# Sine products of the rotary step moved ahead of two evictions, and weight loads that no longer wait for gate stores

## The chip, the cores and the metric

The kernel runs on one core of a Trainium2 chip, as one program. The metric is the device time of one execution in microseconds (us). The core has five engines that work side by side: TensorE (PE, matmuls), VectorE (DVE), ScalarE (ACT), GpSimd (POOL) and SyncE (SP, which here only issues DMAs). Each runs its own list of instructions in order and meets the others at semaphores. Everything is float32.

## The reference

Two layers of an encoder are applied to two request groups, 256 and 512 tokens (6 tiles of 128), width 1024. What the change touches is in the mixer:

```python
h = rms_norm(x, norm_mix_g[l])
u = h @ w_in                                   # one projection for four mixers
qd = axial_rope(rms_norm(qd, att_q_norm_g))    # mixer D: 4 query and 2 key heads of 64
kd = axial_rope(rms_norm(kd, att_k_norm_g))
# rope(x) = x * cos + swapped_halves(x) * sin
g = sigmoid(h @ w_gate + b_gate)               # 4 branches x 1024 columns
x = x + (sum_b g_b * (branch_b @ w_branch_b)) @ w_out
x = x + hierarchical_moe(rms_norm(x))          # 16 experts, top 2
```

## The kernel before

**Weights in chunks.** The mixer's weights come in 14 chunks of 2 MB, through the two halves of the tile `ring`: at, cv, gate0 to gate2, ml, na, mo, nv, gate3 to gate7. SyncE loads chunk c into half c % 2 as soon as the last product of chunk c-2 is done (L1268), with `load_chunk` (L671). In layer 0 each of the first eight such loads is followed on the same queue by two transfers of 3 MB that initialise the expert rows (L1276). Ahead of the load that follows a gate chunk, SyncE waits as well until all stores of that chunk's gates have landed (L1269 to L1272).

**Products.** A chunk of cv, gate, ml or na has two groups, and a group is 7 products (r = 0 to 6) of four matmuls each (L732), 2.7 us a product (a Strassen-like scheme: sums of halves instead of 8 products). Products go in turn to two PSUM banks. Product i may start when what stood in its bank, product i-2's result, has been evicted (`proj_ev`, L723). ScalarE evicts r = 0, 2, 3 and 6, VectorE r = 1, 4 and 5 (L1032); GpSimd forms differences of the weights in place (L1233, L1234, L1240, L1242).

**Gates.** A group's two gate rows are built in `gbuf`, two slots. ScalarE applies tanh and stores each slot (384 KB) to DRAM (`store`, L913): slot (g+1) % 2 first, while product r = 6 is being finished, then the other. VectorE's eviction at r = 1 of the next group writes the slot that was stored first, and its eviction at r = 4 the other; each waits for that slot's store (`gate_out`, L1027). Later the gates are read back by `load_gates` (L676), 1.5 MB at a time; its first call follows the last product of gate6 with no wait for gate6's own stores.

**Rotary step.** `rope(dve, done, part, piece)` (L561) treats half of the tiles. Piece 0 squares and sums; piece 1 scales by the reciprocal root (L574) and by the gains (L575); piece 2 forms four products with the sine (L580); the last piece multiplies by the cosine (L582) and adds (L583). Half 0 runs in the layer's head, half 1 among the cv products, where the order is written out by `schedule`: piece 1 after product i = 1, pieces 2 and 3 after product i = 5. TensorE turns q and k to columns (L804) after products 3, 5, 7, 9, 11 and 13; the turns of half 1 are the ones after 9, 11 and 13.

**After that** come attention D with the convolution (L1054, on VectorE) spread over gate products, the ml and na chunks, attention A (L1067, L1070, L1077), and the mLSTM steps: scores on TensorE (L831), which wait until VectorE has finished the heads (L1160 to L1169, `mlh_done`). `tail` holds the branch products, the output projection and the experts.

Of the kernel before, what the change touches and what calls it, by code (L numbers as in the profile page):

```python
# [109 lines left out]
def schedule():  # L110
# [4 lines left out]
    def add(kind, *key):  # L115
        i = count.get(kind, 0)
        count[kind] = i + 1
        at[(kind, *key)] = i
        steps.append((kind, i, key))
# [48 lines left out]
    for i in range(2 * PRODUCTS):  # L168
        product("cv", i // PRODUCTS, i % PRODUCTS)
        if i in (1, 5):  # L170
            add("rope", 1, 1 + i // 5)
        if i == 5:
            add("rope", 1, 3)
        if i in (3, 5, 7, 9, 11, 13):
            add("turn", "qk", (i - 3) // 2)
    add("glu")
# [73 lines left out]
def program(nc, x_prompt, x_sample, wd, wb, we, wr, pp_in, rows_in, gain_in, bias_in, ffn_in, consts_in, gate_dram, blocks, x_dram, y_prompt, y_sample):  # L250
# [13 lines left out]
    with ctx:  # L264
# [143 lines left out]
        gate_out = [sem("gate_out0"), sem("gate_out1")]  # L408
# [152 lines left out]
        def rope(dve, done, part, piece):  # L561
            h4 = lambda a: a.rearrange("p t (h d) -> p t h d", d=HD)
            n = T // 2
            tiles = slice(part * n, (part + 1) * n)
            qk, tmp, cols = atr[:, tiles, 0:384], rope_tmp[:, tiles, :], slice(18 + 18 * part, 36 + 18 * part)
            if piece == 0:
                evicted(dve, at[("proj", "at", part * n + n - 1)])
                done(tt(tmp, qk, qk, ALU.mult))
                done(reduce_(msq[:, cols].rearrange("p (t h) -> p t h", t=n), h4(tmp), AX.X, ALU.add))
                done(ts_(msq[:, cols], msq[:, cols], 1.0 / HD, EPS, ALU.mult, ALU.add), mix_var)  # L570
            elif piece == 1:
                dve.wait_ge(mix_rs, 1 + part)
                r = rstd[:, cols].rearrange("p (t h) -> p t h", t=n).unsqueeze(3).to_broadcast([P, n, 6, HD])
                done(tt(h4(qk), h4(qk), r, ALU.mult))  # L574
                done(tt(qk, qk, rows[:, R_ATT:R_ATT + 384].unsqueeze(1).to_broadcast([P, n, 384]), ALU.mult))  # L575
            elif piece == 2:
                for a in range(4):
                    o, other = 16 * a, 16 * (a ^ 1)
                    s = sin[:, tiles, o:o + 16].unsqueeze(2).to_broadcast([P, n, 6, 16])
                    done(tt(h4(tmp)[:, :, :, o:o + 16], h4(qk)[:, :, :, other:other + 16], s, ALU.mult))  # L580
            else:
                done(tt(h4(qk), h4(qk), cos[:, tiles, :].unsqueeze(2).to_broadcast([P, n, 6, HD]), ALU.mult))  # L582
                done(tt(qk, qk, tmp, ALU.add), rope_done)  # L583

        def head_vector(dve, layer):
            done = Tally(dve, v_head)

            def combine(t):
                dve.wait_ge(gathered[t], 16 * TOP * layer)
                for c in range(TOP):  # L590
                    done(stt(x[:, t, :], y_back(t, c), w_top[c][:, t:t + 1], x[:, t, :], ALU.mult, ALU.add),  # L591
                         x_new if c == TOP - 1 else None)

            def variance(t):
                dve.wait_ge(h_sq, t + 1)  # L595
                ts_(msq[:, 8 + t:9 + t], msq[:, t:t + 1], 1.0 / D, EPS, ALU.mult, ALU.add).then_inc(h_var, 1)  # L596

            def scale(t):
                dve.wait_ge(h_rs, t + 1)
                if t == 0:  # L600
                    dve.wait_ge(gain_row_in, 16 * (layer + 1))
                if t >= 2 and layer < L:
                    dve.wait_ge(ht_mm, t - 1)
                to = h_flat[:, t, :] if layer == L else hb[:, t % 2, :]
                done(stt(to, x[:, t, :], rstd[:, t:t + 1], gain, ALU.mult, ALU.mult), h_done)  # L605

            if layer == 0:
                for t in range(T - 1):
                    variance(t)
                    scale(t)  # L610
            else:
                combine(0)
                variance(0)
                scale(0)
                combine(1)
                variance(1)
                for t in range(2, T):
                    combine(t)
                    scale(t - 1)
                    if t < T - 1:  # L620
                        variance(t)
            if layer == L:
                variance(T - 1)
                scale(T - 1)
                return
            dve.wait_ge(consts_done, 16)
            dve.wait_ge(params_in, 32 * (layer + 1))
            rope(dve, done, 0, 0)
            variance(T - 1)
            scale(T - 1)  # L630
            for piece in (1, 2, 3):
                rope(dve, done, 0, piece)
            done(ts_(bg_half, pp[:, PP_BG:PP_BG + 32], 0.5, None, ALU.mult), bgh_done)

        def rope_power(pool, part):
# [625 lines left out]
        def mix(layer):  # L1261
            with nc.Block() as block:
                @block.sync
                def _(sp):
                    head_sync(sp, layer)
                    sp.wait_ge(ht_ev, 2 * T)
                    for c in range(2, MIX_CHUNKS):
                        sp.wait_ge(proj_mm, last_proj[c - 2] + 1)  # L1268
                        if CHUNK_NAMES[c - 2].startswith("gate"):  # L1269
                            stores = int(CHUNK_NAMES[c - 2][4:]) * 2 + 2  # L1270
                            for s in range(2):
                                sp.wait_ge(gate_out[s], 16 * stores)  # L1272
                        load_chunk(sp, layer, c)
                        if layer == 0:
                            for e in range(2 * (c - 2), min(2 * (c - 1), NE)):
                                sp.dma_start(expert_rows[e], h_flat).then_inc(rows_init, 16)  # L1276
                    sp.wait_ge(proj_mm, last_proj[MIX_CHUNKS - 2] + 1)
                    load_gates(sp, 0)
                    sp.wait_ge(mlpv_mm, units_of["ml"])
                    load_branch(sp, layer, 0)  # L1280

                @block.gpsimd
                def _(pool):

                    head_gpsimd(pool, layer)
                    mix_gpsimd(pool, layer)

                @block.tensor
                def _(pe):
                    head_tensor(pe, layer)  # L1290
                    mix_tensor(pe, layer)

                @block.scalar
                def _(act):
                    head_scalar(act, layer)
                    mix_scalar(act)

                @block.vector
                def _(dve):
                    head_vector(dve, layer)  # L1300
                    mix_vector(dve, layer)
# [615 lines left out]
```

## Time and profile before

| | |
|---|---|
| median of 3 runs | 2170.09 us (2168.86 to 2170.42) |
| profiled execution | 2168.86 us, of which the span is 2167.0 us |
| TensorE busy | 2014.3 us, 93% |
| VectorE busy | 972.3 us, 45% |
| ScalarE busy | 526.8 us, 24% |
| GpSimd busy | 341.9 us, 16% |
| mean granted TensorE clock | 0.972 of full speed |

A timeline row gives the start (us from the span's start), the duration of the whole row, the engine, the source line, the operation with output<-inputs, its form and how many instructions the row merges. At its end stands, in brackets, how long the engine had been idle and what ended that. SPq and ACTq rows are DMA issues, not transfers. One float32 matmul shows as two records, so 8 records of L732 are one product.

### The profile page before, as it was taken

Reading aid. Unit: us, or ns where it says so; the run is one execution under the profiler, and the core shown is the slowest. Engines: PE = TensorE matmul, PEld = TensorE weight load, DVE = VectorE, ACT = ScalarE, POOL = GpSimd, SP = SyncE. Lnnn points to the kernel's source line nnn. Section 1 sums busy time; section 2 is a strip of 40 time slices with the busy share of each in tenths; the row PEclk is TensorE's granted clock in tenths of the full one; section 3 lists DMA queues with packets and bytes.
Section 4 is the critical chain, followed back from the end, with each engine's and each line's share of the span. In section 5 each row is a group of like instructions: output and inputs, shape, how many; then the busy total and the mean of one; then the engine's idle time right before and its main releaser. Section 6 shows DMA issues by size and latency. Waiting matters only on the chain. (4 is left out here: it accounts for less than half of the span.)

```text
span 2167.0 us, 24027 instructions
## 1 busy us (share of the span) xinstructions
PE 2014.3 (93%) x8788; PEld 1258.0 (58%) x8788; DVE 972.3 (45%) x1820; ACT 526.8 (24%) x1126; POOL 341.9 (16%) x278
## 2 busy tenths in 40 slices
PE   7999999999999996999499999999999999969990
PEld 4555665555565554888255556645555555558870
DVE  3688425343546544111276882344444384431114
ACT  3233213345320010111123341134453100011111
POOL 2321220122210011000233222112122000110003
PEclk9999999999999997999799999999999999979995
DMA  5555556121127613998451212121111464169955
GB/s 209 204 222 221 217 198 267 54 92 62 63 86 272 248 59 134 363 371 306 165 196 43 80 69 89 43 78 69 69 68 59 171 235 180 66 243 363 363 196 184
DMA packets 67331, 361.83 MB, mean 167 GB/s; under 512 B 5776, under 2 KB 6160, under 8 KB 54032
## 3 DMA queue, kind: packets, MB, share of 16 engines
q1 hardware_dynamic: 42304, 276.40, 33.6%
q10 hardware_dynamic: 18000, 58.73, 6.8%
q0 software_dynamic: 6912, 25.17, 3.1%
q8 instruction: 72, 1.18, 0.2%
q14 instruction: 43, 0.35, 0.1%
HBM read 249.13 MB, written 111.15 MB: 166 GB/s over the span
## 5 line engine op out<-in xcount | busy, mean ns | idle before, releaser
L732 PE MATMUL bank<-x,ring 128*128 128x384 f32 x1056 | 363.4, 493 | 1.2 <-POOL ring L1240 1.2
L732 PE MATMUL bank<-hT,ring 128*128 128x384 f32 x1056 | 360.7, 491 | 2.9 <-ACT gbuf L923 2.9
L732 PEld LDWEIGHTS bank<-hT,ring 128*128 128x128 f32 x1056 | 195.6, 190 | 149.3 <-issue 26.9
L732 PEld LDWEIGHTS bank<-x,ring 128*128 128x128 f32 x1056 | 195.7, 191 | 148.5 <-issue 27.8
L896 ACT ACTIVATE sums<-bank 128x384 f32<-128x384 f32 x132 | 64.8, 491 | 294.8 <-PE bank L732 293.3
L1054 DVE SCALAR_TENSOR_TENSOR reg_a<-cvx,pp,reg_a 128x783 f32<-128x783 f32 x120 | 129.3, 1078 | 4.3
L710 PE MATMUL bank<-ring,hT 128*128 128x272 f32 (+1 forms) x384 | 127.9, 493 | 0.0
L1766 DVE SCALAR_TENSOR_TENSOR prob<-prob,bank 128x256 f32<-128x256 f32 x30 | 12.6, 421 | 229.1 <-ACT prob L1586 229.1
L1032 DVE SCALAR_TENSOR_TENSOR gbuf<-bank,sums 128x384 f32<-128x384 f32 x96 | 53.5, 558 | 136.3 <-PE bank L732 105.9
L710 PEld LDWEIGHTS bank<-ring,hT 128*128 128x128 f32 x384 | 72.5, 190 | 51.6 <-issue 43.7
L1559 ACT ACTIVATE prob<-x 128x1024 f32<-128x1024 f32 x12 | 12.7, 1057 | 328.7 <-DVE x L1670 328.7
L1417 PE MATMUL bank<-oT,wide 128*128 128x384 f32 x256 | 83.5, 487 | 8.5 <-DVE reg_b L1659 5.6
L519 PE MATMUL bank<-ring,hT 128*128 128x512 f32 x192 | 88.0, 613 | 1.6 <-ACT hT L538 1.6
L1430 PE MATMUL bank<-wide,reg_b 128*128 128x512 f32 x192 | 86.9, 597 | 2.7 <-DVE reg_b L1661 2.7
L1430 PE MATMUL bank<-ring,reg_b 128*128 128x512 f32 x192 | 85.2, 596 | 0.0
L1233 POOL TENSOR_TENSOR ring<-ring 128x512 f32<-128x512 f32 x44 | 62.8, 1426 | 127.8 <-PE bank L732 76.3
L1417 PE MATMUL bank<-oT,reg_a 128*128 128x384 f32 x256 | 82.9, 486 | 0.0
L460 POOL DMA_INDIRECT oT<-blocks,slots x12 | 12.6, 1050 | 433.1 <-POOLq L1641 415.6
L1240 POOL TENSOR_TENSOR ring<-cvx,ring 128x512 f32<-128x512 f32 x20 | 25.5, 1276 | 324.3 <-PE bank L732 324.3
L1067 DVE TENSOR_TENSOR prob<-bank,wide 128x512 f32<-128x512 f32 (+1 forms) x48 | 28.9, 602 | 100.7 <-PE bank L750 99.9
L1417 PEld LDWEIGHTS bank<-oT,wide 128*128 128x128 f32 x256 | 48.3, 190 | 43.7 <-issue 10.9
L907 ACT ACTIVATE gbuf<-gbuf,small 128x384 f32<-128x384 f32 x96 | 59.0, 615 | 55.6 <-DVE gbuf L1032 47.9
(261 smaller groups left out, 2970.5 us busy)
## 6 DMA issues: line engine op xcount, KB each, us to landing
ring<-in_wd SPq DMA_DIRECT2D x28, 2048.0 KB, 8.5
blocks<-hT SPq DMA_DIRECT2D x16, 3072.0 KB, 20.8
gate_dram<-gbuf ACTq DMA_DIRECT2D x64, 384.0 KB, 2.3
ring<-gate_dram SPq DMA_DIRECT2D x16, 1536.0 KB, 6.5
oT<-in_we SPq DMA_DIRECT2D x8, 2048.0 KB, 12.1
ring<-in_we SPq DMA_DIRECT2D x8, 2048.0 KB, 12.0
wide<-in_we SPq DMA_DIRECT2D x8, 2048.0 KB, 11.7
reg_b<-in_we SPq DMA_DIRECT2D x8, 2048.0 KB, 11.7
```

The costliest lines, as they stand in the source:

```text
L519: mm = nc.tensor.matmul(bank[t % 2][:, :], hT[:, k, t * P:(t + 1) * P], w[:, k, :], start=(k == 0), stop=(k == KD - 1))
L710: mm = nc.tensor.matmul(bank[i % 2][:, 0:n], hT[:, k, u * P:(u + 1) * P], w[:, k, 0:n], **st)
L732: mm = nc.tensor.matmul(bank[i % 2][:, 0:HALF], w[:, k, :], a[:, k, :], start=(k == 0 and r in (0, 1, 3)), stop=(k == 3), skip_group_check ...
L896: out(activate(sums[:, r // 2 if r < 3 else 0, :], b, ACT.Copy, scale=scale), i)
L907: done(activate(c, c, ACT.Tanh, scale=0.5, bias=half(n)), cv_tanh if name == "cv" else None)
L1032: stt(out_of(name, g, n, hf), b, scale, sums[:, 1 if r == 5 else 0, :], ALU.mult, ALU.add).then_inc(proj_ev[i % 2], 1)
L1054: done(stt(y, src, w, y, ALU.mult, ALU.add), last)
L1067: done(tt(grid(prob[:, s, 0:S]), grid(scores), bias_tab[:, 2 * hp + s, 7 - 2 * r:7 - 2 * r + S // GRID, :], ALU.add), score_free)
L1233: done(tensor_(b12, b12, b11, ALU.subtract), t_done)
L1240: done(tensor_(b11, t2_of(name, g), b11, ALU.subtract), t_done)
L1417: mm = nc.tensor.matmul(bank[q % 8][:, 0:HALF], wb_sb[m // 4][:, n, k, (m % 4) * P:(m % 4 + 1) * P], oT[:, 2 * n + k, half[hf]], start=(k ...
L1430: mm = nc.tensor.matmul(bank[o % 4][:, :], mT[:, k, t * P:(t + 1) * P], out_w[c][:, k, :], start=(k == 0), stop=(k == KD - 1))
```

## The change

Two edits, both in the order of things; no arithmetic is changed. The four sine products (L580) become part of piece 1, and the last piece is now called piece 2. So for half 1 they are issued right after L575, where they used to come after the evictions of products r = 4 and r = 5. For half 0 the order stays. And SyncE loads the next chunk after a gate chunk without waiting for the stores of its gates.

```diff
--- before.py
+++ after.py
@@ -169,8 +169,6 @@
         product("cv", i // PRODUCTS, i % PRODUCTS)
         if i in (1, 5):
             add("rope", 1, 1 + i // 5)
-        if i == 5:
-            add("rope", 1, 3)
         if i in (3, 5, 7, 9, 11, 13):
             add("turn", "qk", (i - 3) // 2)
     add("glu")
@@ -573,7 +571,6 @@
                 r = rstd[:, cols].rearrange("p (t h) -> p t h", t=n).unsqueeze(3).to_broadcast([P, n, 6, HD])
                 done(tt(h4(qk), h4(qk), r, ALU.mult))
                 done(tt(qk, qk, rows[:, R_ATT:R_ATT + 384].unsqueeze(1).to_broadcast([P, n, 384]), ALU.mult))
-            elif piece == 2:
                 for a in range(4):
                     o, other = 16 * a, 16 * (a ^ 1)
                     s = sin[:, tiles, o:o + 16].unsqueeze(2).to_broadcast([P, n, 6, 16])
@@ -628,8 +625,8 @@
             rope(dve, done, 0, 0)
             variance(T - 1)
             scale(T - 1)
-            for piece in (1, 2, 3):
-                rope(dve, done, 0, piece)
+            rope(dve, done, 0, 1)
+            rope(dve, done, 0, 2)
             done(ts_(bg_half, pp[:, PP_BG:PP_BG + 32], 0.5, None, ALU.mult), bgh_done)
 
         def rope_power(pool, part):
@@ -1266,10 +1263,6 @@
                     sp.wait_ge(ht_ev, 2 * T)
                     for c in range(2, MIX_CHUNKS):
                         sp.wait_ge(proj_mm, last_proj[c - 2] + 1)
-                        if CHUNK_NAMES[c - 2].startswith("gate"):
-                            stores = int(CHUNK_NAMES[c - 2][4:]) * 2 + 2
-                            for s in range(2):
-                                sp.wait_ge(gate_out[s], 16 * stores)
                         load_chunk(sp, layer, c)
                         if layer == 0:
                             for e in range(2 * (c - 2), min(2 * (c - 1), NE)):
```

VectorE at the cv products of a layer, before. `reg_a<-bank, sums` is the eviction of a product (bank0, bank1 are the two PSUM banks, here of r = 1, 4, 5 and, last, r = 1 of the next group); `oT<-reg_b,consts` are the four sine products.

```order
L1032 SCALAR_TENSOR_TENSOR reg_a<-bank1,sums 128x384
L574 TENSOR_TENSOR reg_b<-reg_b,small 128x3x384
L575 TENSOR_TENSOR reg_b<-reg_b,rows 128x3x384
L1032 SCALAR_TENSOR_TENSOR reg_a<-bank0,sums 128x384
L1032 SCALAR_TENSOR_TENSOR reg_a<-bank1,sums 128x384
L580 TENSOR_TENSOR oT<-reg_b,consts 128x18x16 x4
L582 TENSOR_TENSOR reg_b<-reg_b,consts 128x3x384
L583 TENSOR_TENSOR reg_b<-reg_b,oT 128x3x384
L1032 SCALAR_TENSOR_TENSOR reg_a<-bank0,sums 128x384
```

And with the change (its own line numbers):

```order
L1029 SCALAR_TENSOR_TENSOR reg_a<-bank1,sums 128x384
L572 TENSOR_TENSOR reg_b<-reg_b,small 128x3x384
L573 TENSOR_TENSOR reg_b<-reg_b,rows 128x3x384
L577 TENSOR_TENSOR oT<-reg_b,consts 128x18x16 x4
L1029 SCALAR_TENSOR_TENSOR reg_a<-bank0,sums 128x384
L1029 SCALAR_TENSOR_TENSOR reg_a<-bank1,sums 128x384
L579 TENSOR_TENSOR reg_b<-reg_b,consts 128x3x384
L580 TENSOR_TENSOR reg_b<-reg_b,oT 128x3x384
L1029 SCALAR_TENSOR_TENSOR reg_a<-bank0,sums 128x384
```

The sine products now stand ahead of the evictions of r = 4 and r = 5. The instructions are otherwise the same.

SyncE at the end of the mixer, with the semaphores that each issue waits for, before. `in_wd` are the weight chunks, `gate_dram` the stored gates:

```order
L1276 DMA blocks<-hT 128x6x1024 x2
L671 DMA ring<-in_wd 128x4096 [waits proj_mm]
L671 DMA ring<-in_wd 128x4096 [waits gate_out1,gate_out0,proj_mm] x3
L676 DMA ring<-gate_dram 128x4x768 [waits gate_out1,gate_out0,proj_mm]
L680 DMA wide<-in_wb 128x4096 [waits mlpv_mm]
L1262 UNCONDITIONAL_BRANCH
```

And with the change:

```order
L668 DMA ring<-in_wd 128x4096 [waits proj_mm]
L1269 DMA blocks<-hT 128x6x1024 x2
L668 DMA ring<-in_wd 128x4096 [waits proj_mm] x4
L673 DMA ring<-gate_dram 128x4x768 [waits gate_out1,gate_out0,proj_mm]
L677 DMA wide<-in_wb 128x4096 [waits mlpv_mm]
L1259 UNCONDITIONAL_BRANCH
```

The three loads that waited for `gate_out0` and `gate_out1` now wait for the product alone; three more of them stand earlier in the layer. The read of the gates keeps its wait.

## Rows read from the trace of the kernel before

**Rows 1.** The page: busy time, share of the span, instructions.
```profile
PE 2014.3 (93%) x8788; PEld 1258.0 (58%) x8788; DVE 972.3 (45%) x1820; ACT 526.8 (24%) x1126; POOL 341.9 (16%) x278
```

**Rows 2.** Waits of all engines: who waited for whom; total us, times, longest.
```profile
POOL ring L1233 <- DMA ring<-in_wd: 51.3, 2, 26.3
...
DVE gbuf L1032 <- DMA gate_dram<-gbuf: 15.2, 2, 7.9
...
PE bank L831 <- DVE reg_a L1169: 4.8, 5, 1.7
```

**Rows 3.** Timeline, layer 0, second rope half: start, us, engine, line, [idle <-releaser].
```profile
72.88 2.31 DVE L575 TENSOR_TENSOR reg_b<-reg_b,rows 128x1152 f32<-128x1152 f32 x1
74.05 2.26 POOL L1233 TENSOR_TENSOR ring<-ring 128x512 f32<-128x512 f32 x1
75.22 0.56 DVE L1032 SCALAR_TENSOR_TENSOR reg_a<-bank,sums 128x384 f32<-128x384 f32 x1
76.39 1.27 POOL L1234 TENSOR_TENSOR dg<-ring 128x512 f32<-128x512 f32 x1
...
77.34 5.33 PE L732 MATMUL bank<-hT,ring 128*128 128x384 f32 x16
...
77.86 1.94 DVE L580 TENSOR_TENSOR oT<-reg_b,consts 128x288 f32<-128x288 f32 x4
```

**Rows 4.** Timeline, layer 1, first rope half, VectorE and GpSimd.
```profile
1117.82 2.26 POOL L1234 TENSOR_TENSOR dg<-ring 128x512 f32<-128x512 f32 x1
...
1118.99 2.89 DVE L580 TENSOR_TENSOR oT<-reg_b,consts 128x288 f32<-128x288 f32 x4
```

**Rows 5.** Timeline, layer 1, second rope half: the same product as 77.34.
```profile
1145.36 5.33 PE L732 MATMUL bank<-hT,ring 128*128 128x384 f32 x16
```

**Rows 6.** Timeline, layer 0, last product of gate5 (chunk 11).
```profile
529.68 5.43 PE L732 MATMUL bank<-hT,ring 128*128 128x384 f32 x16
...
534.56 0.33 ACTq L913 DMA_DIRECT2D gate_dram<-gbuf  x1
...
539.86 0.56 DVE L1032 SCALAR_TENSOR_TENSOR gbuf<-bank,sums 128x384 f32<-128x384 f32 x1 [7.00 <-ACT sums L896]
540.40 0.33 SPq L671 DMA_DIRECT2D ring<-in_wd  x1
...
544.62 1.13 PE L831 MATMUL bank<-reg_b 64*128 64x512 f32 x4 [0.88 <-DVE reg_a L1169]
```

**Rows 7.** Timeline, layer 0, last product of gate6 (chunk 12).
```profile
592.34 0.38 SPq L676 DMA_DIRECT2D ring<-gate_dram  x1
...
594.69 0.33 ACTq L913 DMA_DIRECT2D gate_dram<-gbuf  x1
...
600.86 0.56 DVE L1032 SCALAR_TENSOR_TENSOR gbuf<-bank,sums 128x384 f32<-128x384 f32 x1 [7.89 <-DMA gate_dram<-gbuf]
...
605.61 1.13 PE L831 MATMUL bank<-reg_b 64*128 64x512 f32 x4 [1.74 <-DVE reg_a L1169]
```

**Rows 8.** DMA issues: name, queue, count, KB each, median us to landing.
```profile
ring<-in_wd SPq DMA_DIRECT2D x28, 2048.0 KB, 8.5
...
ring<-gate_dram SPq DMA_DIRECT2D x16, 1536.0 KB, 6.5
...
blocks<-hT ACTq DMA_DIRECT2D x30, 512.0 KB, 10.7
```

**Rows 9.** DMA queues in 436 to 444 us: packets, MB, share.
```profile
q1 hardware_dynamic: 143, 2.10, 70.8%
```

**Rows 10.** DMA queues in 592 to 600 us: packets, MB, share.
```profile
q1 hardware_dynamic: 528, 1.57, 62.1%
```

**Rows 11.** Timeline, layer 0, after gate0 (chunk 2): VectorE's next eviction.
```profile
150.31 0.56 DVE L1032 SCALAR_TENSOR_TENSOR gbuf<-bank,sums 128x384 f32<-128x384 f32 x1 [2.53 <-PE bank L732]
```

**Rows 12.** Windows: stretch, us, PE, PEld, DVE, ACT, POOL, PEclk, DMA, GB/s.
```profile
600.00:610.00 10.00, 8.26 (x30) 4.59 (x29) 6.93 (x24) 1.10 (x2) 3.33 (x4) 0.84 0.04 14
662.00:666.00 4.00, 1.08 (x4) 0.34 (x2) 0.77 (x2) 0.00 (x0) 0.00 (x0) 1.00 0.96 373
```

## The prediction

> **What bounds the kernel now.** I read the page first: TensorE is busy for 2014.3 of 2167.0 us, 93% [rows 1]. So a microsecond of TensorE stall costs a microsecond, unless a later stage was waiting for something else, and an edit on another engine counts only if it makes TensorE wait or stops it from waiting. Then the list of waits, for what the removed waits could have been holding up. Only GpSimd ever waits for a weight chunk, twice, 26.3 us at the longest [rows 2]. No TensorE row in that list names a weight load among the mixer's products, and GpSimd is 16% busy. VectorE waits twice for a gate store, 7.9 us at the longest, and TensorE waits up to 1.7 us for L1169, VectorE's last step of an mLSTM head [rows 2]. Last the timeline around both edits [rows 3 to 7, 11]. There the reader is to see that the sine products are moved from a place with room into one with none, and that the removed wait kept a 2 MB load and two gate stores apart.
>
> **Part 1, the sine products in the head (half 0).** The order of the instructions stays. Nothing.
>
> **Part 2, the sine products among the cv products (half 1, once per layer).** Before, VectorE ends L575 at 72.88 + 2.31 = 75.19 and evicts product r = 4 at 75.22; product r = 6, which needs that bank, starts at 77.34, right behind r = 5 and a turn, so it did not wait [rows 3]. The eviction ended at 75.78, so there are 77.34 - 75.78 = 1.56 us of room. Now four sine products come in between. Undisturbed they take 1.94 us [rows 3], 0.4 us more than the room. But they won't be undisturbed. GpSimd is in L1233 until 74.05 + 2.26 = 76.31 and has L1234 behind it at 76.39 [rows 3]. In the head of layer 1 the same four rows began beside one running L1234 and took 2.89 us, 0.95 more, and that L1234 took 2.26 where 1.27 is its undisturbed time [rows 4, 3]. Two engines that each lose a whole piece look like one waiting for the other, not like both running slower. In the new place there are two GpSimd instructions: the rest of L1233 (76.31 - 75.22 = 1.1 us, of which some 0.1 is start-up that overlaps) and then L1234, which comes up while the first sine product ends (another 1.1). So 1.94 + 1.0 + 1.1 = 4.0, less about 0.1 of gaps: the sine products end near 79.1, the eviction (0.56, which was not stretched beside L1233 [rows 3], since it reads PSUM) near 79.7, and r = 6 starts 2.4 us late. Bounds: 0.4 us if GpSimd disturbs nothing, 2.6 if each wait is whole. I take 2.4, since the nearest row is the same instructions beside the same neighbour. In layer 1 the same product stands at 1145.36 [rows 5], with the same spacing around it, so again 2.4. The evictions of r = 5 and onward follow within their room. The rotary step itself ends within 2 us of where it did, and its first turn comes only after product 9, some 8 us later, so nothing waits for that. Sum: 2 x 2.4 = **+4.8 us**.
>
> **Part 3, what the earlier loads give.** Six loads per layer start earlier, the one after gate5 at the end of r = 6, which is 529.68 + 5.43/2 = 532.4 in place of 540.40 [rows 6]; the others gain less. No TensorE product waited for a chunk, and a load lands 8.5 us after its issue [rows 8], with the 14 products of the chunk between (14 x 2.7 = 38 us) to cover it. Gain 0.
>
> **Part 4, what they cost.** At the end of a gate chunk the two stores now leave while the load is running. The trace has this collision once per layer already: after gate6 the gates are read back (1536 KB) with no wait for the stores. The read is issued at 592.34, the first store at 594.69, and VectorE, which needs that slot, goes on at 600.86, after 7.89 us of idleness; TensorE's score L831 then waits 1.74 us for L1169 [rows 7]. Without a collision, after gate5: store at 534.56, eviction at 539.86 (held by ScalarE's eviction just before, not by the store), L831 waits 0.88 [rows 6]. The difference, 1.74 - 0.88 = 0.86 us of TensorE, is the price of a store that landed about 0.9 us too late; the chain of VectorE rows from L1032 to L1169 has no slack.
> With the change gate5 looks like gate6, but with 2048 KB in the way. When does its first store land? Lower bound: 6.2 us after its issue, as at gate6 (600.86 - 594.69), 540.7, which delays the eviction by 0.9. Upper: the load lasts 2 us longer than the read of gates (8.5 against 6.5 [rows 8]), and if the store has to see all of it pass, it lands at 532.4 + 8.5 (600.86 - 592.34) + 2.0 = 542.9, a delay of 3.0; a store beside loads that never pause took 10.7 for 512 KB [rows 8], which agrees with the slower end. I take the middle, 2.0, since both ends rest on rows of other transfers. TensorE pays it at L831: 2 x 2.0 = **+4.0 us**, between 1.8 and 6.0.
>
> The other five boundaries. After gate0 VectorE needs the slot at 150.31 [rows 11]; with the load now some 6 us ahead of that, the store may land at 151 to 154. That VectorE falls behind by 1 to 3 us costs TensorE nothing as long as the bank is free when r = 3 starts, which is a product and some small matmuls later, about 4 us. After gate1 and gate3 the same. After gate2 come ml groups, which don't use the slots; after gate4 the first store leaves ahead of the load. I take 0 for these, up to 1 us each as the bound, 3 per layer.
>
> **Sum.** 4.8 + 4.0 = +8.8 on the profiled execution's own 2168.86 (span 2167.0 and 1.9 around it): 2177.7. That execution is 1.2 under the median of the three runs, so the forecast for the median is **2179 us**, 0.4% slower. (A measurement of this kernel tells about 0.2%, 4.3 us, from no change.)
>
> **The rivals.**
> - *The stores get their share, and only the sine products cost.* For it: at gate6 both transfers overlapped and the store was under 1 us late [rows 7]. Then part 4 is 2 x 0.9 and the time 2168.9 + 4.8 + 1.8 + 1.2 = 2176.7.
> - *The stores wait for the whole load.* Packets speak for it: the chunk load moves 2.10 MB in 143 packets, the read of gates 1.57 MB in 528 [rows 9, 10], so a packet of the first is five times as large, and if the engines take turns by packets, the store's small ones pass one at a time between large ones and the last comes out with the load. Then part 4 is 2 x 3.0 and the time 2180.9. The Trainium skill, DMA: Bandwidth & Descriptors, section Queues, rings and completion order, says just that: an engine goes round its queues and changes only at the end of a packet. By that rule the upper bound is the value; if the engines shared by bytes, the lower one would be. No row before has a store beside a lone chunk load.
> - *TensorE's clock falls as well.* At gate6 of layer 0, behind the 1.74 us idle and short matmuls, the granted clock averages 0.84 over 600 to 610, so it was at 1.2 GHz for part of it, which is 10 x 0.16 = 1.6 us lost; in 662 to 666 TensorE was idle for 2.9 of 4 us and the clock stayed at full [rows 12]. With about 2.9 us (0.88 + 2.0) of idleness at gate5 and 2.4 at the cv products, one to three of four places may fall: 2180.5 to 2184. The Trainium skill, TensorE: Matmul & The Clock Gate, Part 1, has the clock halved after idleness and given back after activity, with a phase that the program doesn't set; that speaks for a chance and not for a certainty, and rows 12 show both outcomes.
> - *VectorE's four rows slip through.* If the sine products and GpSimd don't block each other and the stores are on time, parts 2 and 4 are 0.8 and 0 to 1.6, and the time 2171 to 2172.5: no measurable change. Against it: rows 4.
> - *Faster.* The load after each gate chunk, 3 to 8 us earlier, relieves a wait of TensorE that the trace hides, GpSimd's preparation of the next group (L1233) being the place. GpSimd's two waits for a chunk, 51.3 us in all [rows 2], are where it would show. It decides only if GpSimd's products, not TensorE's, set the pace behind them; then up to 1 us at each of 12 loads comes back, and with the sine products at their lower bound 0.8 the time is 2170.1 - 12 + 0.8 = 2159. Against it: GpSimd is busy for 16% [rows 1] and comes to those instructions long ahead of TensorE.
>
> **Chances.** Forecast as worked out 0.34 (its own range 2176 to 2182); stores wait for the whole load 0.12; clock falls 0.16; stores get their share 0.18; slip through 0.16; faster 0.04. The slip-through case and a quarter of the one in which the stores get their share lie within 0.2%, the others are slower: slower 0.76, same 0.20, faster 0.04. The range that should hold the time 8 times in 10 is 2171.5 to 2185.
>
> **What would show each step.** Sine products: between L575 and the r = 4 eviction a row of four that takes about 3.9 us, then a TensorE wait of 2.4 us for VectorE's L1032 at r = 6, in both layers; a row of 1.94 would prove the blocking wrong. Stores: the chunk load's issue directly at the end of r = 6, the first gate store landing 6 to 8 us after its issue, VectorE waits for gate stores 8 or more in number and not 2, and L831 after gate5 waiting 2.9 us and not 0.88. If those waits are there and TensorE's list of waits has not grown, the slack was larger than I read. If TensorE's waits grow by 9 us and the time doesn't, something later absorbed them, and the argument from 93% is wrong.

## The result, and the profile after

| | before | after |
|---|---|---|
| median | 2170.01 us (4 runs, 2168.86 to 2170.42) | 2205.38 us (4 runs, 2200.30 to 2208.35) |
| profiled execution | 2168.86 us, span 2167.0 | 2208.06 us, span 2206.2 |
| ratio of the times | | 1.0162 (95% interval 1.0138 to 1.0185) |

The change makes the kernel 1.6% slower, 35.4 us on the medians. The forecast was 2179 us in a range of 2171.5 to 2185, so the direction was right, and the size was four times too small: it had +8.8 us.

First the page of the kernel after: the row of TensorE, and the issues of the weight loads and of the gate stores (KB each, median us to landing).

```profile
PE 2031.8 (92%) x8788; PEld 1266.1 (57%) x8788; DVE 969.7 (44%) x1820; ACT 526.7 (24%) x1126; POOL 342.4 (16%) x278
...
ring<-in_wd SPq DMA_DIRECT2D x28, 2048.0 KB, 10.0
...
gate_dram<-gbuf ACTq DMA_DIRECT2D x64, 384.0 KB, 2.3
```

Set this beside [rows 1] and [rows 8]. The same 8788 matmuls are busy for 2031.8 - 2014.3 = 17.5 us more, and TensorE idles for (2206.2 - 2031.8) - (2167.0 - 2014.3) = 21.7 us more. The granted clock says what the extra busy time is: its mean is 0.964 in this execution and 0.972 before, and 2206.2 x 0.036 - 2167.0 x 0.028 = 18.7 us, an estimate of the time lost at the lower clock that agrees with the 17.5. So some 45% of the loss is clock and not waiting. A weight load takes 10.0 us and not 8.5, since more of them share the DMA engines with something.

The list of waits of the kernel after (engine, tile and line, what it waited for: us in total, times, longest):

```profile
DVE gbuf L1029 <- DMA gate_dram<-gbuf: 75.6, 9, 11.3
...
POOL ring L1230 <- DMA ring<-in_wd: 51.1, 2, 26.1
...
PE bank L729 <- issue: 15.6, 14, 2.2
...
PE bank L828 <- DVE reg_a L1166: 12.5, 5, 5.1
```

Line 1029 was L1032 before, L828 was L831, L1166 was L1169, L1230 was L1233. VectorE's wait for a landed store has gone from 2 times and 15.2 us to 9 times and 75.6 us, TensorE's wait for the mLSTM step from 4.8 to 12.5 us, and GpSimd's wait for a chunk is what it was [rows 2]: the earlier loads brought nothing, as forecast.

Where the 39.2 us between the two profiled executions arise is found by pairing the starts of the same instructions (gate stores, evictions, products) and noting where the distance grows:

| stretch | layer 0 | layer 1 |
|---|---|---|
| cv products (sine products moved) | +4.2 | +2.5 |
| behind gate0 / gate1 (net of what a later slack gives back) | +3.1 / +3.1 | +1.7 / +1.7 |
| behind gate2, gate4 | 0 | 0 |
| behind gate3 | +1.6 | +1.6 |
| behind gate5 | +8.1 | +7.9 |
| behind gate6 | -2.1 | 0 |
| branch products, experts | +1.7 and +3.1 | +1.7 |
| head | -1.4 | 0 |

The sum is 38.5. The timeline of the kernel after at three of these places, in order of time (start, duration, engine and line; in brackets the idle time ahead of the row and what ended it):

```profile
72.61 2.26 POOL L1230 TENSOR_TENSOR ring<-ring 128x512 f32<-128x512 f32 x1
...
73.78 3.83 DVE L577 TENSOR_TENSOR oT<-reg_b,consts 128x288 f32<-128x288 f32 x4
...
74.96 1.36 POOL L1231 TENSOR_TENSOR dg<-ring 128x512 f32<-128x512 f32 x1
...
77.65 1.15 DVE L1029 SCALAR_TENSOR_TENSOR reg_a<-bank,sums 128x384 f32<-128x384 f32 x2
...
78.31 6.12 PE L729 MATMUL bank<-hT,ring 128*128 128x384 f32 x13 [2.24 <-issue]
...
147.03 0.35 SPq L668 DMA_DIRECT2D ring<-in_wd  x1
...
147.70 0.33 ACTq L910 DMA_DIRECT2D gate_dram<-gbuf  x1
...
159.01 0.56 DVE L1029 SCALAR_TENSOR_TENSOR gbuf<-bank,sums 128x384 f32<-128x384 f32 x1 [8.51 <-DMA gate_dram<-gbuf]
...
159.67 2.82 PE L729 MATMUL bank<-x,ring 128*128 128x384 f32 x8 [2.02 <-issue]
...
543.06 0.33 SPq L668 DMA_DIRECT2D ring<-in_wd  x1
...
545.07 0.33 ACTq L910 DMA_DIRECT2D gate_dram<-gbuf  x1
...
554.21 0.56 DVE L1029 SCALAR_TENSOR_TENSOR gbuf<-bank,sums 128x384 f32<-128x384 f32 x1 [10.84 <-DMA gate_dram<-gbuf]
...
558.97 2.08 PE L828 MATMUL bank<-reg_b 64*128 64x512 f32 x4 [4.72 <-DVE reg_a L1166]
```

At 73.78 the four sine products take 3.83 us, the row that was expected near 3.9, and TensorE waits 2.24 us at 78.31. ("<-issue" there hides VectorE: the eviction ends at 78.2, and the product follows at once; a releaser named "issue" is worth a look at the other engines' rows.) At 147.03 a load leaves 0.67 us ahead of the first store of gate0, VectorE gets its slot at 159.01, and TensorE waits 2.02 us at a boundary that I had booked at nothing. Behind gate5 the load leaves at 543.06 and the store at 545.07, VectorE goes on at 554.21, and TensorE waits 4.72 us where it waited 0.88 [rows 6]. In layer 1 the wait behind gate5 is 5.14 us. The clock behind that wait (stretch, its length, busy time of the engines, granted clock, DMA share, GB/s):

```profile
548.00:556.00 8.00, 6.25 (x36) 4.44 (x34) 1.58 (x7) 3.15 (x7) 1.27 (x1) 1.00 0.57 188
556.00:560.00 4.00, 1.03 (x4) 0.53 (x4) 3.39 (x14) 0.00 (x0) 0.02 (x1) 0.70 0.00 0
560.00:566.00 6.00, 6.00 (x14) 2.69 (x11) 2.81 (x6) 2.34 (x6) 3.48 (x3) 0.50 0.00 0
```

While TensorE idles, the clock falls from 2.4 to 1.2 GHz (0.50), and it stays there for the next 6 us and more. So gate5 costs 4.72 - 0.88 = 3.84 us of wait and 8.1 - 3.84 = 4.3 us of clock.

The stretches at the branch products and the experts are clock too. The kernel after at these three places, in the order of the table (layer 0 twice, then layer 1):

```profile
684.00:688.00 4.00, 4.00 (x9) 2.22 (x8) 3.78 (x7) 0.00 (x0) 0.00 (x0) 0.59 1.02 416
1059.00:1067.00 8.00, 6.36 (x33) 6.36 (x34) 0.00 (x0) 1.08 (x2) 0.00 (x0) 0.57 0.76 280
1769.00:1773.00 4.00, 4.00 (x8) 2.07 (x7) 3.76 (x8) 0.00 (x0) 0.00 (x0) 0.57 1.03 419
```

That is 4 x 0.41 = 1.6, 8 x 0.43 = 3.4 and 4 x 0.43 = 1.7 us lost, for +1.7, +3.1 and +1.7; in the kernel before the clock stood at full at the same instructions. The -2.1 behind gate6 is in the main the reverse: the fall of [rows 12], worth 1.6 us, is not there in the kernel after.

### The profile page after: what moved, and what is told of

Its sections match the earlier page's. It is cut to its first block and busy times, and to the rows that moved or that the text cites. A ratio compares the mean times of both kernels' runs of the same rounds, so it can differ in the third digit from the quotient of the medians.

```text
span 2206.2 us, 24015 instructions
## 1 busy us (share of the span) xinstructions
PE 2031.8 (92%) x8788; PEld 1266.1 (57%) x8788; DVE 969.7 (44%) x1820; ACT 526.7 (24%) x1126; POOL 342.4 (16%) x278
## 5 line engine op out<-in xcount | busy, mean ns | idle before, releaser
L1759 DVE SCALAR_TENSOR_TENSOR prob<-prob,bank 128x256 f32<-128x256 f32 x30 | 12.6, 421 | 230.3 <-ACT prob L1579 230.3
L1230 POOL TENSOR_TENSOR ring<-ring 128x512 f32<-128x512 f32 x44 | 62.0, 1409 | 127.5 <-PE bank L729 76.3
L458 POOL DMA_INDIRECT oT<-blocks,slots x12 | 12.6, 1050 | 436.5 <-POOLq L1634 419.4
L1237 POOL TENSOR_TENSOR ring<-dg,ring 128x512 f32<-128x512 f32 x24 | 30.5, 1270 | 278.7 <-PE bank L729 278.7
```

The lines of the kernel that those rows point to most:

```text
L1230: done(tensor_(b12, b12, b11, ALU.subtract), t_done)
L1237: done(tensor_(b11, t2_of(name, g), b11, ALU.subtract), t_done)
```

## The experiments

Theories behind the first set: (A) the two parts of the change add up, and the cost is late stores plus the clock; (B) they interact. The medians of the kernel before on the same chip were 2169.14, 2169.68 and 2169.39 us in the three sets.

### One part at a time

`rope_only` is the kernel before with the sine products moved as in the change, ahead of the two evictions (the expectation says "behind its cosine products", which is not where they stand), `nowait_only` the kernel before with the four lines of the loads' wait taken out.

> The kernel before with VectorE's sine products moved behind its cosine products as in the change; the loads' waits stay. Theory A (the two parts are independent; each costs what its place in the changed kernel's trace shows): the sine row of the second half of the tokens takes about 3.8 us beside GpSimd's row, TensorE's product that reads the ring waits about 2.2 us in each layer, no store lands later than before. 2 x 2.4 = 4.8 us for the wait, and up to 1.7 us more in layer 0, where the granted clock fell behind it: 2175 to 2177 us, ratio 1.0022 to 1.0032. Theory B (the parts interact: the sine move is dear only because the loads no longer wait, or cheap for that reason): outside 2173 to 2179 us.

> The kernel before without the waits of the chunk loads for the stores of gate rows; the rotation is as before. Theory A (nearly all of the 35 us is the stores that land late beside a load, plus the clock that falls while TensorE waits): the boundaries of gates 0, 1, 3 and 5 cost together 7 + 7 + 3 + 16 us over the two layers less what the next stage gives back (about 5), so about 28 to 31 us: 2198 to 2201 us, ratio 1.013 to 1.0145; first stores of these gates land 9 to 12 us after issue against 2.3 us. Theory B (the stores' delay was only what my prediction said, 4 us over both layers, and the rest came from the interplay with the rotation): about 2174 us.

| | median | ratio (95%) |
|---|---|---|
| rope_only | 2177.60 us | 1.0036 (1.0023 to 1.0049) |
| nowait_only | 2198.92 us | 1.0137 (1.0120 to 1.0154) |

The parts cost 8.5 and 29.8 us, together 38.2 beside the 35.4 of both; within the intervals they add up. In nowait_only gate5 costs 7.7 and 7.2 us, gate0 and gate1 net 3.1 and 1.7 in layer 0, then 1.7 and 1.7 in layer 1, gate3 1.6 and 1.5: as in the kernel after within 0.1 us, but for gate1 in layer 0 (3.1 there) and gate5 (8.1 and 7.9 there). rope_only came out 0.6 us above its expectation. In its profiled execution TensorE's product starts 2.4 us late in both layers, and TensorE is busy for 2.9 us more than before: here too a part is clock. It stood at 0.59 in 1043 to 1047 us and at 0.58 in 1736 to 1740, among the experts and the branch products, and not at the cv products, where it fell in the kernel after.

### Who waits for the late store

`three_slots` is nowait_only with a third place for the gate rows, from chunk gate3 on (the expectation speaks of gates 6 and 7; the index in the code counts groups, two to a chunk, so that gate3 to gate7 have the third place).

```diff
+        gate_slot = [gbuf[:, 0, :], gbuf[:, 1, :], cvx[:, 1, 0:TOK]]
+        slot_of = lambda g, n: (g + n) % 2 if g < 6 else (2 * (g - 6) + n) % 3
```

> As the kernel without the waits, but the gate rows of gates 6 and 7 take turns over three places (the third in a buffer that is idle at that time), so that VectorE's next eviction behind gate 5 and gate 6 does not wait for the store issued just before. The stores still land late. Theory A (the loss at gate 5 is VectorE's wait for a place, and the clock that falls behind it): the 8 us per layer at gate 5 go, the boundaries of gates 0, 1 and 3 stay at 1.6 to 4 us each, and the 2 us that gate 6 costs in layer 0 in the kernel before go too: 2178 to 2185 us, 16 to 20 us faster than without the third place. Theory B (the load beside TensorE's operands or the load's own lateness slows the stage, whoever waits for the place): no gain, about 2199 us.

It took 2181.83 us, ratio 1.0056 (1.0040 to 1.0073), 17.1 us under nowait_only, as theory A has it. Its timeline behind gate5:

```profile
541.08 0.33 SPq L683 DMA_DIRECT2D ring<-in_wd  x1
...
543.10 0.33 ACTq L924 DMA_DIRECT2D gate_dram<-cvx  x1
...
548.41 0.56 DVE L1049 SCALAR_TENSOR_TENSOR gbuf<-bank,sums 128x384 f32<-128x384 f32 x1 [7.02 <-ACT sums L907]
...
553.16 1.13 PE L842 MATMUL bank<-reg_b 64*128 64x512 f32 x4 [0.89 <-DVE reg_a L1186]
```

The store still lands 9.1 us after its issue, but nobody needs its slot: VectorE goes on at 548.41, released by ScalarE as before, and TensorE waits 0.89 us. The 17.1 us agree with the 1.6 + 1.5 + 7.7 + 7.2 = 18.0 of gate3 and gate5 in nowait_only, and gate0 and gate1, without the third place, still cost 3.9 and 3.1 us in layer 0 and 1.8 and 1.7 in layer 1, 2.3 more than in nowait_only, where the clock did not fall behind gate0 as it does here (0.58 in 159 to 163 us). So the load does not slow the products; only the wait for the slot does.

### Why the store is late

`small_packets` is nowait_only with each load as four transfers of 1024 columns, the same bytes. `after_issue` has the kernel before's rule loosened: a load waits until both stores are issued, not landed. `half_first` sends half of the load at once and the other half when the stores have landed.

```diff
 small_packets
+            for o in range(0, CW, 1024):
+                sp.dma_start(ring[:, c % 2, o:o + 1024], wd[layer * CHUNKS + c][:, o:o + 1024]).then_inc(chunk_in[c % 2], 16)
 after_issue (in place of the wait for gate_out; ScalarE, behind its second store)
+                            sp.wait_ge(issued, int(CHUNK_NAMES[c - 2][4:]) * 2 + 2)
+                        activate(small[:, 318:319], ones[:, 0:1], ACT.Copy).then_inc(issued, 1)
```

> As the kernel without the waits, but each chunk load is made of four transfers of 1024 columns (rows of a quarter the size on the DMA engines), the same bytes. Theory P (a store's small packets take turns with the load's large packets, so that the load's packet size sets how late a store lands): first stores land 4 to 6.5 us after issue instead of 9 to 12, gate 5 costs 0 to 3 us per layer, and the time is 2172 to 2182 us. Theory V (what decides is how many bytes of the load stand ahead of the store, or how many bytes per us the engines move): stores still land 9 us or later, time as without the waits, 2195 to 2203 us.

> As the kernel before, but a load behind a gate chunk waits only until both stores are issued (one tiny instruction of ScalarE behind the second store signals it), not until they have landed. The load and the stores then still run at the same time. Theory F (what is issued first is served first: a store is late only when the load's bytes are queued ahead of it): the stores land after 2.3 to 3 us, VectorE never waits for them at gates 0 to 5, and the time is that of the kernel before, 2168 to 2172 us, ratio 0.999 to 1.001. Theory S (two transfers at a time slow each other whichever comes first): stores land after 5 us or more, gate5 costs 1 to 8 us per layer, 2175 us or more.

> Each chunk load is two transfers of 2048 columns; the first half leaves as soon as the ring slot is free, the second half waits until the gate stores have landed. Theory F (a store lands when all bytes queued ahead of it have passed, then its own): first stores land about half a load earlier than behind a whole load, 9.1 less some 4.2 = 4.5 to 5.5 us after issue, VectorE's wait at gate5 ends before its operand is there, and the time is 2168 to 2174 us. Theory P (sharing by turns, the store's time set by its own packets against those of the load while both run): the store gets slower only while the half runs, landing after 3 to 4 us, time the same. If stores still land 8 us or later, both fall and the time stays near 2190.

First stores' landing after their issue, and the times:

| | behind gate5, layer 0 | behind gate3, layer 0 | behind gate0, layer 1 | median | ratio (95%) |
|---|---|---|---|---|---|
| nowait_only | 9.1 us | 9.5 us | 10.3 us | 2198.92 us | 1.0137 |
| small_packets | 8.3 us | 8.2 us | 7.3 us | 2186.08 us | 1.0073 (1.0054 to 1.0092) |
| half_first | 4.2 us | 4.7 us | 7.0 us | 2171.63 us | 1.0005 (0.9995 to 1.0015) |
| after_issue | 2.3 us | 2.3 us | 2.3 us | 2169.45 us | 1.0000 (0.9990 to 1.0009) |

small_packets was a miss for both theories: at the three places the stores land 0.8 to 3 us sooner, not at the 4 to 6.5 us of theory P and not where they were as in theory V, and the time lies between the two forecasts. Its 12.8 us under nowait_only come from stores that land just within the slack: gate0, gate1 and gate3 net 1.5 us over both layers where they net 11.3, and gate5 costs 6.5 and 5.4 us for 7.7 and 7.2. after_issue is as theory F has it, and theory S falls. Both theories forecast the time of half_first, and its 4.2 us at gate5 lies between the 3 to 4 of theory P and the 4.5 to 5.5 of theory F, so this run does not choose between them; its 7.0 us at gate0, where the store is issued only 0.7 us behind the half load, are later than either. The DMA engines' own record tells what happened. Queue q1 carries SyncE's transfers, q10 ScalarE's stores (packets, MB, share of 16 engines). The kernel after, in 545 to 548, 548 to 550, 550 to 551 and 551 to 555 us, the store having been issued at 545.07:

```profile
q1 hardware_dynamic: 71, 1.16, 101.3%
...
q1 hardware_dynamic: 31, 0.51, 94.6%
q10 hardware_dynamic: 15, 0.05, 5.7%
...
q1 hardware_dynamic: 14, 0.13, 43.9%
q10 hardware_dynamic: 27, 0.08, 20.4%
...
q10 hardware_dynamic: 246, 0.66, 41.6%
q1 hardware_dynamic: 14, 0.07, 4.0%
```

small_packets, in 533 to 536, 536 to 539 and 539 to 542 us, store issued at 533.60:

```profile
q1 hardware_dynamic: 225, 0.84, 94.3%
...
q1 hardware_dynamic: 227, 0.81, 87.4%
q10 hardware_dynamic: 35, 0.11, 8.8%
...
q10 hardware_dynamic: 247, 0.66, 55.5%
q1 hardware_dynamic: 109, 0.38, 31.5%
```

after_issue, in 535 to 537.13 us and from the load's issue at 537.13 to 540, stores issued at 535.50 and 536.49:

```profile
q10 hardware_dynamic: 108, 0.33, 38.3%
...
q1 hardware_dynamic: 30, 0.49, 59.9%
q10 hardware_dynamic: 180, 0.45, 43.0%
```

Behind a running load the store's first packet moves more than 3 us after its issue, and 0.66 of the two stores' 0.79 MB pass when the load is all but through. When the store goes first, its first packet moves 0.8 us after the issue, and 108 packets within 1.6 us. So the load holds the first packet back for about 3 us.

The Trainium skill, DMA: Bandwidth & Descriptors, section Queues, rings and completion order, has each engine go round its queues and change at the end of a packet, and puts such a packet at 9 to 17 descriptors as a rule. The trace does not show the packets of its own count taking turns one by one: none of the store's for 3 us, then 15 to the load's 31, then 27 to 14. The same holds at gate6 of the kernel before, where both have small packets: in 594 to 598 us, the store having been issued at 594.69, 443 packets of the read pass and none of the store. A load's 143 packets [rows 9] are about 9 for each of the 16 DMA engines. If those 9 are one packet in the Trainium skill's sense, an engine would finish its share of the load first, which is near what is seen; that reading was not tested.

What holds the first packet back was not found. What the kernels do show is that the bytes of the load issued ahead of the store decide most, at gate5 a whole load 9.1, half of one 4.2, none 2.3 us, and the size of its packets the lesser part.

### Wait and clock apart

`filler` is nowait_only with 34 idle matmuls in TensorE's wait behind gate5, written into an unused part of a bank and never read; `filler20` has 20 of them.

```diff
                 if (g, hp, j) == PADDED:
+                    pe.wait_ge(decay_done, 2 * NEXT)
+                    for _ in range(34):
+                        nc.tensor.matmul(bank[2][:, HALF:512], hT[:, 0, 0:P], hT[:, 0, 0:P], start=True, stop=True)
```

> The kernel without the loads' waits, and at the one place behind gate5 where TensorE then waits 4.8 us for VectorE it first does 34 matmuls of 128 columns into an unused part of a bank (their result is never read; about 4 us of work that fits in the wait). Theory C (of the 8 us that gate5 costs per layer, 3.8 are the wait and about 4 are the clock at 1.2 GHz behind it, which falls because TensorE was idle): the clock stays at 2.4 GHz behind gate5, the stage costs about 4 us instead of 8 in each layer, and the time is 6 to 8 us under the 2198.9 of the kernel without waits, 2190 to 2193 us. Theory D (the slow stretch behind the wait is not due to the idleness: the short matmuls with their loads of 128 rows, or the running load, slow it): the stretch stays at 1.2 GHz or as slow, 2197 to 2200 us.

> The kernel without the loads' waits with 20 idle matmuls in TensorE's wait behind gate5 instead of 34. In the run with 34 the clock stayed at full, but each took 0.23 us and not 0.12, so they overran the wait by 2.8 us. 20 take 4.5 us, under the 4.85 of the wait. Theory C (the clock behind the wait costs 3.7 us in layer 0 and some 3 in layer 1, and only idleness makes it fall): gate5 costs 3.8 to 4.3 us per layer, the time is 6 to 8 us under the kernel without waits, 2190 to 2193 us, and 2 to 5 us under the run with 34. Rival (with the matmuls fewer, the short idleness left is enough for the clock to fall): 2194 us or more.

filler took 2194.46 us (ratio 1.0106, 1.0089 to 1.0122), less of a gain than expected, because the matmuls ran from 548.63 to 556.31, 0.23 us each, longer than the wait. (The expected 4 us for 34 took the time of one of a matmul's two records, 0.11 us, for the matmul.) filler20 took 2190.54 us (1.0097, 1.0078 to 1.0115), 8.4 us under nowait_only. Behind gate5, nowait_only with the scores on both sides of the stretch, and then filler20:

```profile
554.00:562.00 8.00, 6.09 (x13) 2.76 (x14) 5.03 (x16) 2.03 (x6) 3.50 (x3) 0.50 0.00 0
...
555.91 2.08 PE L831 MATMUL bank<-reg_b 64*128 64x512 f32 x4 [4.85 <-DVE reg_a L1169]
...
566.70 1.13 PE L831 MATMUL bank<-reg_b 64*128 64x512 f32 x4
```

```profile
552.00:564.00 12.00, 11.44 (x53) 6.55 (x52) 7.72 (x23) 2.83 (x7) 3.52 (x3) 1.00 0.00 1
```

The timeline of filler20 there (the 40 records are the 20 idle matmuls):

```profile
549.44 4.63 PE L831 MATMUL bank<-hT 128*128 128x128 f32 x40
...
554.63 1.13 PE L838 MATMUL bank<-reg_b 64*128 64x512 f32 x4 [0.56 <-DVE reg_a L1176]
...
561.67 1.13 PE L838 MATMUL bank<-reg_b 64*128 64x512 f32 x4
```

From this score to the next it is 7.04 us, in nowait_only from 555.91 to 566.70, 10.79 us. The work between is the same, so the clock cost 3.75 us in layer 0, and keeping TensorE at work, with nothing useful, saved it: the idleness brought the clock down, and not the short matmuls or the load. The late store's own wait remains, as expected.

### Why the sine products are slow

`rope_late_prep` is rope_only with GpSimd's preparation of the next group of weights held back from product 2 to product 5.

```diff
-                pool.wait_ge(proj_mm, at[("proj", *paired[q - 1], 2)] + 1)
+                pool.wait_ge(proj_mm, at[("proj", *paired[q - 1], 5 if q == 1 else 2)] + 1)
```

> The kernel before with the sine products moved, and GpSimd's two instructions that then stand beside them (the preparation of the next group of weights) held back until three products later. Theory G (VectorE's two-operand rows from memory and GpSimd's block each other): the sine row of half 1 takes 1.94 to 2.1 us instead of 3.83, TensorE waits 0.3 to 0.6 us instead of 2.2 in each layer, and the time is 3 to 6 us under the 2177.6 of the same move alone: 2171 to 2175 us. Theory H (the row is slow for a reason of its own, as its operands or place): it stays at 3.8 us and the time at 2176 to 2179 us.

It took 2171.95 us (1.0007, 0.9998 to 1.0017), 5.7 us under rope_only. Its timeline:

```profile
75.16 1.94 DVE L581 TENSOR_TENSOR oT<-reg_b,consts 128x288 f32<-128x288 f32 x4
...
77.28 1.27 POOL L1234 TENSOR_TENSOR ring<-ring 128x512 f32<-128x512 f32 x1 [3.38 <-PE bank L733]
...
77.78 5.40 PE L733 MATMUL bank<-hT,ring 128*128 128x384 f32 x16 [0.35 <-issue]
...
78.63 2.26 POOL L1235 TENSOR_TENSOR dg<-ring 128x512 f32<-128x512 f32 x1
...
79.80 2.30 DVE L584 TENSOR_TENSOR reg_b<-reg_b,oT 128x1152 f32<-128x1152 f32 x1
```

The same four instructions in the same place take 1.94 us with GpSimd silent and 3.83 beside it. That shows the blocking. VectorE and GpSimd now stretch each other one step later (2.26 us for GpSimd's row at 78.63 against 1.27 for the one at 77.28, 2.30 for VectorE's against 1.36 for the same row in the kernel after), where nothing waits for them.

### A version that beats both?

Gate6 has the same collision in the kernel before, with the read of the gates as the transfer ahead [rows 7]. `before_three` gives the kernel before the third place; `issue_gate6` is after_issue with that read, too, waiting for the stores' issue.

> The kernel before with all its waits, and a third place for the gate rows from chunk gate3 on, so that VectorE's next eviction behind gate6 does not wait for the store that stands behind the read of the gates. If the wait for the place is what gate6 costs (0.9 us of TensorE and, in layer 0, 1.6 us of clock): 0.5 to 3.5 us under the kernel before, 2166.5 to 2169.5 us, with the stores still landing after 5.5 us. If the read itself slows the stage: no gain.

> Loads behind gate chunks wait for the issue of the two stores, and so does the read of the gates behind gate6, which in the kernel before leaves ahead of them. Theory F (served in the order of issue): gate6's stores land after 2.3 to 3 us instead of 5.5 to 6, VectorE does not wait for them, TensorE's score behind them waits 0.9 us instead of 1.7, and the time is 0.5 to 3.5 us under the kernel before (the larger figure if the clock no longer falls there in layer 0): 2166.5 to 2169.5 us. Rival (the read, now 2 us later, is late for what needs it, or something else takes the place): no gain, 2169 to 2171 us.

2169.25 us (0.9994, 0.9985 to 1.0003) and 2168.97 us (0.9997, 0.9988 to 1.0006): no measurable gain. In issue_gate6 VectorE never waits for a store any more and the score behind gate6 waits 1.00 us instead of 1.74, so the step does what it should, but it is worth under a microsecond per layer. The clock fall of layer 0 behind gate6 [rows 12] is gone in both, and was already gone in rope_only and half_first: it is not a fixed cost of the kernel before. But the granted clock is 0.57 in 663 to 667 us of before_three and in 664 to 668 of issue_gate6, at the branch products, where it stood at full in the kernel before. In these two traces a fall went at one place and came at another, and that takes back most of what the step gives.

## Why the prediction was wrong, point by point

- *Sine products, +2.4 us a layer.* Right in mechanism and size: row 3.83 us (3.9 forecast), start of the product 2.4 us late in both layers, as forecast. What the step left out is the clock: in layer 0 of the kernel after it stood at 0.61 in 80 to 84 us, and the part cost 4.2 there. rope_only cost 8.5 us where 4.8 were booked; the 5.7 us that rope_late_prep takes off it are 3.8 of wait (2 x 1.9) and the rest clock: the two falls of rope_only among experts and branch products are not in its trace, the one behind gate6 is.
- *Earlier loads, gain 0.* Right, GpSimd's waits are unchanged.
- *Gate5, +2.0 us a layer, 3.0 at most.* This term failed twice. The landing was mis-sized by taking the middle between two bounds: the upper one, a store that sees the whole load pass, was nearly the true one, and still 0.8 us short. It says 10.5 us from the load's issue to the store's landing (532.4 to 542.9); it was 545.07 + 9.0 - 543.06 = 11.0, and 11.15 to VectorE's eviction, which is how the bound was counted. The load itself took 10.5 us beside the stores, while the sum used the undisturbed 8.5. The lower bound came from a read of 1.5 MB; behind 2 MB in packets about as small the store took 8.3 us (small_packets) where it took 6.0 behind the read, so that bound was too low for a load. That made the wait 3.84 us instead of 2.0.
- *The clock.* The second half of the failure. It was booked at nothing in the sum and stood among the rivals at about 1.6 us a place, from the one fall behind gate6. Behind gate5 it fell in both layers of each kernel with the long wait, and cost 3.75 us where it was taken away by itself.
- *The other five boundaries, 0, at most 1 each.* The largest miss of the sum. Wrong at gate0, gate1 and gate3, right at gate2 and gate4. "The store may land at 151 to 154" was computed with the load's issue but without the stretched load and, in layer 0, the writes of expert rows behind it on the same queue (second store 12.6 us after its issue). It landed near 159 in time shifted by 2.7 us, and the room of 4 us was used up, with 2 us of TensorE's wait on top. The three cost 9.6 + 3.2 = 12.8 us net over both layers where the bound was 6.
- *Rivals.* "The stores wait for the whole load" had the mechanism in its effect, at 2180.9, but not for its reason: the packets of store and load do not take turns one by one (above). "Clock falls" had the other half, at up to 2184. They were priced as alternatives, though the longer wait is what brings the clock down: they come together. Put right term by term, the sum is 2178.9 + 3.7 (wait at gate5) + 8.3 (clock behind it) + 12.8 (gate0, gate1, gate3) + 1.7 (clock behind the cv products) = 2205.4 us, and the other stretches net 3 us in the profiled execution, which are falls of the clock that came or went (shown above at the branch products, the experts and gate6) and 1.4 us less in the head. That the sum meets the median of 2205.4 is luck, since it leaves out those 3 us, and the profiled execution lies 2.7 over the median.

## What to carry to other kernels

A wait that looks idle may be what keeps a small urgent transfer ahead of a large one that is not urgent: before removing it, price the small transfer as landing after all bytes that it now stands behind. It is enough to order the issues (after_issue), no landing need be waited for. Where a wait of TensorE grows from under 1 to 4 or 5 us, book the clock with it and not as a rival, and where two bounds for a landing are far apart, find out which row has the same transfer ahead before taking the middle.

## What the runs showed of the hardware that was not expected

- A 384 KB store issued 0.5 to 2 us behind a 2 MB load moves its first packet 3.5 to 4.3 us after its issue, where it needs 0.8 with no load ahead, and lands 8.9 to 10.3 us after its issue (10.5 to 12.9 with two 3 MB writes queued behind the load); issued ahead of it, 2.3 to 3.0 us behind gate5 and up to 4.2 behind gate0 and gate1 of layer 0. Four transfers in place of one take 0.8 to 3.2 us off the landing of a first store at gates 0, 3 and 5.
- The clock halved at each of the 4.7 to 5.1 us waits behind gate5 (kernel after and nowait_only, both layers). Shorter waits went both ways. After the 2.24 us wait at the cv products it halved in layer 0 of the kernel after and not in rope_only; after 1.74 us it halved at gate6 in layer 0 of the kernel before [rows 12]; at gate0 it halved after 1.97 us in three_slots and stayed at full after 2.02 in the kernel after and 2.38 in nowait_only; at the branch products of layer 0 it halved after 3.22 us in the kernel after and stayed at full after 3.17 in the kernel before.
- An fp32 matmul of 128 columns with a fresh 128-row weight load took 0.23 us in a row of its kind (34 in 7.7 us), a third of the 0.68 us of one of 384 columns (2.7 us for four).
